# Paired high and low weight matmuls, interleaved step by step, and feature blocks by three narrow matmuls

**Profile.** One profiled execution on the slowest core, in us unless ns is written; L12 is line 12 of the kernel. 1 busy time (PEld: TensorE's weight loads), 2 busy tenths in 40 slices (PEclk: granted clock), 3 DMA queues, 4 the chain that ended last, 5 costly groups with the idle time before them and its releaser, 6 DMA issues.

```text
span 1865.6 us, 24850 instructions
## 1 busy us (share of the span) xinstructions
PE 1778.4 (95%) x9667; PEld 1532.9 (82%) x9667; DVE 1181.3 (63%) x1305; ACT 856.7 (46%) x1033; POOL 80.3 (4%) x130
## 2 busy tenths in 40 slices
PE   8999999989999999999789999999998799989998
PEld 7888899877888888887678888987886687878887
DVE  5666797645766666666756666765557473566665
ACT  5444657644434443435434343654335434444433
POOL 0000001310000000001000000001000000000000
PEclk9999999989999999999699999999999899999999
DMA  7655464324555555644224555463552264445552
GB/s 235 199 181 182 148 191 137 113 87 139 189 194 185 174 179 182 194 152 147 68 68 150 188 190 176 147 203 130 186 181 91 91 203 156 160 140 186 194 188 90
DMA packets 212801, 298.28 MB, mean 160 GB/s; under 512 B 12341, under 2 KB 168570, under 8 KB 212730
## 3 DMA queue, kind: packets, MB, share of 16 engines
q1 hardware_dynamic: 212730, 297.30, 48.8%
HBM read 296.21 MB, written 1.05 MB: 159 GB/s over the span
## 4 chain that ended last, share of the span: by engine, by line
PE 88%; DVE 5%; ACT 4%; issue 2%; POOL 1%; DMA 0%; POOLq 0%; DVEq 0%; ACTq 0%
PE PS L383 25%; PE PS L389 13%; PE PS L316 12%; PE PS L317 11%; PE PS L318 11%; PE PS L374 2%; PE PS L376 2%; PE PS L375 2%; PE PS L655 2%; ACT whi L300 1%; DVE wlo L305 1%; PE PS L824 1%; DVE x_sb L586 1%; ACT xn L597 0%; PE PS L1191 0%
## 5 line engine op out<-in xcount | busy, mean ns | idle before, releaser
L305 DVE TENSOR_TENSOR wlo<-raw,whi 128x2048 fp32r<-128x2048 f32 (+1 forms) x284 | 642.3, 2264 | 227.5 <-ACT whi L300 226.9
L300 ACT ACTIVATE whi<-raw 128x2048 fp32r<-128x2048 f32 (+1 forms) x284 | 536.3, 1890 | 453.1 <-PE PS L389 334.6
L383 PE MATMUL PS<-XT,whi 128*128 128x512 f32 x2016 | 504.5, 393 | 2.2 <-DVE XT L639 2.2
L383 PEld LDWEIGHTS PS<-XT,whi 128*128 128x128 f32 x2016 | 366.9, 189 | 70.7 <-issue 2.6
L389 PEld LDWEIGHTS PS<-XT,wlo 128*128 128x128 f32 x2016 | 274.4, 190 | 19.2
L389 PE MATMUL PS<-XT,wlo 128*128 128x256 f32 x2016 | 280.3, 282 | 0.0
L316 PE MATMUL PS<-whi,aTh 128*128 128x512 f32 x400 | 156.2, 391 | 0.0
L317 PE MATMUL PS<-wlo,aTh 128*128 128x512 f32 x400 | 156.2, 391 | 0.0
L318 PE MATMUL PS<-whi,aTl 128*128 128x512 f32 x400 | 155.6, 389 | 0.0
L316 PE MATMUL PS<-whi,XT 128*128 128x512 f32 (+2 forms) x384 | 152.6, 397 | 1.3 <-ACT V L1723 1.1
L318 PE MATMUL PS<-whi,XT 128*128 128x512 f32 (+2 forms) x384 | 148.5, 387 | 0.0
(11 more groups left out here) (356 smaller groups left out, 2229.1 us busy)
## 6 DMA issues: line engine op xcount, KB each, us to landing
raw<-in_w_in SPq DMA_DIRECT2D x112, 512.0 KB, 4.5
raw<-in_ffn_w_gate SPq DMA_DIRECT2D x88, 512.0 KB, 4.5
raw<-in_ffn_w_up SPq DMA_DIRECT2D x88, 512.0 KB, 4.4
raw<-in_ffn_w_down SPq DMA_DIRECT2D x88, 512.0 KB, 4.1
raw<-in_ssm_w_in SPq DMA_DIRECT2D x48, 512.0 KB, 4.5
raw<-in_w_ffn_in SPq DMA_DIRECT2D x44, 512.0 KB, 4.2
raw<-in_w_ffn_out SPq DMA_DIRECT2D x22, 512.0 KB, 4.1
raw<-in_ssm_w_out SPq DMA_DIRECT2D x16, 512.0 KB, 4.0
```

What stands on the lines that cost most here:

```text
L300: act.activation(whi[s][:, 0:size], raw[s][:, 0:size], ACT.Copy).then_inc(hi_done, 1)
L305: dve.tensor_tensor(wlo[s][:, 0:size], raw[s][:, 0:size], whi[s][:, 0:size].bitcast(FP32), ALU.subtract).then_inc(lo_done, 1)
L383: return pe.matmul(o, whi[n % SLOTS][:, sl], XT[:, k, :, :].rearrange("p a n -> p (a n)"), start=(k == 0), stop=False)
```

**Starting point.**

| | before |
|---|---|
| median of 3 runs | 1867.34 us (1862.88 to 1867.63) |
| profiled execution, its own time | 1867.34 us |
| its span | 1865.6 us |
| TensorE busy | 1778.4 us, 95% |
| VectorE busy | 1181.3 us, 63% |
| ScalarE busy | 856.7 us, 46% |
| mean granted TensorE clock | 0.974 |

**Reference program.**

```python
def swiglu(h, w_gate, w_up, w_down):
    return (jax.nn.silu(h @ w_gate) * (h @ w_up)) @ w_down

# third block, mixers on h = rmsnorm(x, g[0])
proj = h @ w_in[l]
(mq, mk, mv, mo, mi, mf, dq, dk, dv, rq, rk, rv, rg, gates) = split_in(proj)
hm = mlstm(...)                              # from mq, mk, mv, mi, mf
hd = diff_attention(dq, dk, dv, lam)         # queries and keys: dq, dk
hr = retention(rq, rk, rv)                   # queries and keys: rq, rk
y = gm * (hm @ w_mlstm_out[l]) + gd * (hd @ w_diff_out[l]) + gr * (hr @ w_ret_out[l])
```

**Patch.** A paired step now issues the 512-column matmul of the high weights and at once the 256-column matmul of the low weights, for each of the eight parts of the features. The wait for the low part of the weights stands ahead of the block, and the separate wait for the high part is gone. The 16 feature blocks of `dqk` and `rqk` go through `mul_features`: three matmuls of 256 columns, one PSUM bank for a block instead of two, and a ScalarE copy to `QK` instead of a VectorE sum of halves. The waits for free banks follow.

```diff
--- before.py
+++ after.py
@@ -308,9 +308,6 @@
         def wait_block(pe, n, it=0):
             pe.wait_ge(lo_done, n + 1 + SLOTS * it)
 
-        def wait_high(pe, n, it=0):
-            pe.wait_ge(hi_done, n + 1 + SLOTS * it)
-
         def mm3(pe, o, lh, ll, rh, rl, start, stop, **kw):
 
             pe.matmul(o, lh, rh, start=start, stop=False, **kw)
@@ -377,40 +374,30 @@
             m.then_inc(block_used, 1)
             return m
 
-        def high_by_both(pe, o, n, c, k):
-
-            sl = slice(k * 2 * P + c * P, k * 2 * P + (c + 1) * P)
-            return pe.matmul(o, whi[n % SLOTS][:, sl], XT[:, k, :, :].rearrange("p a n -> p (a n)"),
-                             start=(k == 0), stop=False)
-
-        def low_by_high(pe, o, n, c, k):
-
-            sl = slice(k * 2 * P + c * P, k * 2 * P + (c + 1) * P)
-            return pe.matmul(o[:, 0:SEQ], wlo[n % SLOTS][:, sl], XTh[:, k, :], start=False, stop=(k == KD - 1))
+        def mul_pair(pe, o, hi, lo, k):
+
+            pe.matmul(o, hi, XT[:, k, :, :].rearrange("p a n -> p (a n)"), start=(k == 0), stop=False)
+            return pe.matmul(o[:, 0:SEQ], lo, XTh[:, k, :], start=False, stop=(k == KD - 1))
 
         def mul_pairs(pe, n, banks, it=0):
 
-            wait_high(pe, n, it)
+            s = n % SLOTS
+            wait_block(pe, n, it)
             for c in range(2):
                 for k in range(KD):
-                    high_by_both(pe, banks[:, c, :], n, c, k)
-                if c == 0:
-                    wait_block(pe, n, it)
-                for k in range(KD):
-                    m = low_by_high(pe, banks[:, c, :], n, c, k)
+                    sl = slice(k * 2 * P + c * P, k * 2 * P + (c + 1) * P)
+                    m = mul_pair(pe, banks[:, c, :], whi[s][:, sl], wlo[s][:, sl], k)
             m.then_inc(block_used, 1)
 
         def mul_first_pairs(pe, n, norm, banks):
 
-            wait_high(pe, n)
+            s = n % SLOTS
+            wait_block(pe, n)
             for k in range(KD):
                 pe.wait_ge(*normed(norm, k))
                 for c in range(2):
-                    high_by_both(pe, banks[:, c, :], n, c, k)
-            wait_block(pe, n)
-            for c in range(2):
-                for k in range(KD):
-                    m = low_by_high(pe, banks[:, c, :], n, c, k)
+                    sl = slice(k * 2 * P + c * P, k * 2 * P + (c + 1) * P)
+                    m = mul_pair(pe, banks[:, c, :], whi[s][:, sl], wlo[s][:, sl], k)
             m.then_inc(block_used, 1)
 
         def mul_first_features(pe, n, norm, banks=psG):
@@ -1633,11 +1620,9 @@
 
 
             for i in range(8):
-                if i == 2:
+                if i == 4:
                     pe.wait_ge(B["yv"], 1)
-                if i >= 4:
-                    pe.wait_ge(B["fcp"], i - 3)
-                mul_pairs(pe, N["dqk"] + i, pair_banks(i))
+                mul_features(pe, N["dqk"] + i, PS[:, (4 + i) % 8, :])
             def diff_scores(h):
                 if h:
                     pe.wait_ge(B["dm"], h)
@@ -1648,7 +1633,7 @@
                 m.then_inc(B["ssq"], 1)
 
             for c in range(2):
-                pe.wait_ge(B["fcp"], 7 + c)
+                pe.wait_ge(B["fcp"], 6 + 2 * c)
                 chunk(pe, N["dv"] + 2 * c, c)
                 if c == 0:
                     pe.wait_ge(B["fcp"], 8)
@@ -1684,13 +1669,11 @@
 
 
             for i in range(8):
-                if i == 2:
+                if i == 4:
                     pe.wait_ge(B["yv"], 2)
-                if i >= 4:
-                    pe.wait_ge(B["fcp"], 8 + i - 3)
-                mul_pairs(pe, N["rqk"] + i, pair_banks(i))
+                mul_features(pe, N["rqk"] + i, PS[:, (4 + i) % 8, :])
             for c in range(2):
-                pe.wait_ge(B["fcp"], 15 + c)
+                pe.wait_ge(B["fcp"], 14 + 2 * c)
                 chunk(pe, N["rv"] + 2 * c, c)
             pe.wait_ge(B["fcp"], 16)
             pe.wait_ge(B["cp"], 6)
@@ -1737,19 +1720,13 @@
             for t in range(NT):
                 act.activation(ff_s[:, t, 0:width], banks[t], ACT.Square, accum_out=oss[:, i, t:t + 1]).then_inc(B["sq"], 1)
 
-        def pair_banks(i):
-            b = (4 + 2 * i) % 8
-            return PS[:, b:b + 2, :]
-
         def features_act(act, at, n):
-            hi_upto(act, at, n + 9)
-
-        def features_dve(dve, at, n):
             for i in range(8):
-                lo_upto(dve, at, n + i + 2)
-                dve.wait_ge(block_used, n + i + 1)
-                dve.tensor_reduce(out=QK[:, 2 * i:2 * i + 2, :], in_=pair_banks(i).rearrange("p c (h n) -> p c n h", h=2),
-                                  axis=AX.X, op=ALU.add).then_inc(B["fcp"], 1)
+                hi_upto(act, at, n + i + 2)
+                act.wait_ge(block_used, n + i + 1)
+                act.activation(QK[:, 2 * i:2 * i + 2, :], PS[:, (4 + i) % 8, :].rearrange("p (c n) -> p c n", c=2),
+                               ACT.Copy)\
+                   .then_inc(B["fcp"], 1)
 
         def b2_act(act, at):
             hi_upto(act, at, N["if"] + 2)
@@ -1995,7 +1972,6 @@
             dve.wait_ge(B["lam"], 2)
             own.link(dve.tensor_tensor(neglam[:, :], lsum[:, 1:2], lsum[:, 0:1], ALU.subtract))
             own.link(dve.tensor_scalar(neglam[:, :], neglam[:, :], -LAM_INIT, None, ALU.add))
-            features_dve(dve, at, N["dqk"])
             lo_upto(dve, at, N["dv"] + 5)
             for h in range(DH + 3):
                 if h >= 3:
@@ -2046,7 +2022,6 @@
             add_gated(dve, own, N["diff_out"] + 4, 6)
 
 
-            features_dve(dve, at, N["rqk"])
             lo_upto(dve, at, N["rv"] + 1)
             dve.wait_ge(B["rtab"], LH + 1)
             own.link(dve.scalar_tensor_tensor(out=rdec[:, :, :], in0=rdec[:, :, :], scalar=LD ** -0.5,
```

**Estimate beforehand.** TensorE, busy for 95% of the span, was taken to bound every stage touched. Feature blocks 2.8, exposed wait 1.2 and alternation 1.1 gave 5.1, rounded up to 5.7 us: 1873 us, range 1866 to 1884.

**After the run.** Slower: a run takes 0.66% more time than it did.

| | before | after |
|---|---|---|
| median | 1862.88 us (1861.83 to 1867.63, 5 runs) | 1877.07 us (1873.97 to 1878.78, 5 runs) |
| ratio, 95% interval | | 1.0066 [1.0049, 1.0084] |
| profiled execution, span | 1865.6 us | 1873.8 us |
| mean granted TensorE clock in it | 0.974 | 0.978 |
| TensorE busy | 1778.4 us | 1783.9 us |

The change made the kernel slower by 0.66%, about 12.3 us on 1862.88 by the ratio (9.1 to 15.6); the medians alone differ by 14.2 us. Runs of the kernel before lie near 1862 or, at granted clocks of 0.974 to 0.975, near 1867 us, and the profiled one is of the latter, so the two spans are not compared, but stretches at the same granted clock. VectorE is relieved by 19 us, and that bought nothing.

A forecast was written before the change was run, and what follows sets the result against it.

The forecast's parts named there:

- the rounding: At stage starts: small waits were allowed for by raising the sum from 5.1 to 5.7 us.
- strict alternation of widths in the 110 gated blocks: Gated blocks: going from narrow to wide costs about 0.03 us, mostly paid already; 0.01 us a block allowed, 1.1 us.
- Feature blocks by three narrow matmuls: 16 feature blocks: 48 narrow matmuls take 5.76 us against 5.59, 0.17 us more each, 2.8 us in all.
- The wait for the low part, ahead of a block: Free in the gated stages; at the second feature stage's start, block 1's low part comes late, exposing about 1.2 us.
- The relief of VectorE: Feature blocks: 16 VectorE sums become ScalarE copies, but neither engine holds TensorE there, so this returns nothing.
- The other side: Gated blocks: loss belongs to changes between groups of eight, vanishes in steady alternation; about 5 us back, near 1868 us.

**Why the kernel became slower, and where the prediction missed.**

The forecast was slower, with 1873 us as the likeliest time and a range of 1866 to 1884; 1877.07 us was measured, a ratio of 1.0066 [1.0049, 1.0084], or +12.3 us. The direction was right, and each term of the sum but the rounding shows in the runs, but the sizes were off: the sum came to +5.7 us, of which 4.0 were put on the feature blocks and only 1.1 on the gated ones. That the time came so near is partly luck. The forecast added to 1867.34 us, the median of three runs, and five runs gave 1862.88, from which the same sum leads to 1868.6 us. Of the sum, 0.6 us was rounding for small waits that no row stood for, and 16 times 0.17 us is 2.7, not 2.8.

- **Main cause: strict alternation of widths in the 110 gated blocks.** The prediction took from the old groups of eight that a block beginning after narrow work is 0.03 us longer, held this price to be mostly paid already, and allowed 0.01 us a block, 1.1 us. That term was mis-sized, though the upper end of the range allowed for a change of widths that costs more. A pair of one 512-column and one 256-column matmul takes 0.353 us in alternation and 0.349 us in groups of eight. A gate block takes 5.64 us instead of 5.56, an up block 5.65 instead of 5.59, the down block behind them 5.50 instead of 5.46, and a whole stage 192.9 us instead of 191.1 at the same granted clock of 0.99. With the alternation alone the kernel took 1868.48 us against 1862.12, +5.8 us (3.5 to 8.2). This interval overlaps that of the feature blocks below; that alternation is the larger part rests on the stages, 1.8 us in a single gated one against 4.5 us in the two feature stages together.
- **It is the change of width, in strict alternation.** With both matmuls made 512 columns wide, high and low weights still alternating, all steps came back to 0.2268 us (one run). With two wide and two narrow in turn the kernel took 1862.27 us against 1862.12, no difference clear of noise. So there is no fixed price on each change, as four times as many cost nothing more in sum. The wide steps do grow, from 0.229 us on average in groups of eight to 0.233 in groups of two and 0.236 in alternation; the narrow steps fall from 0.119 to 0.115, which offsets it, but are 0.117 in alternation, which does not. What in the engine does this stays open.
- **Feature blocks by three narrow matmuls.** Forecast: 0.17 us more for each of 16 blocks, 2.8 us. Narrow matmuls start every 0.120 us, so 48 take 5.76 us where the paired form took 5.59. Measured over eight blocks it is a little more: 46.38 us instead of 44.67 in the first feature stage, 0.21 us a block and 3.4 us for 16 blocks. With the feature blocks alone the kernel took 1866.54 us against 1862.12, +4.3 us (2.0 to 6.7), with the next term in it.
- **The wait for the low part, ahead of a block.** Forecast: nothing in the gated stages and 1.2 us once, at the start of the second feature stage. The trace shows 1.16 us there, and none in the gated stages; with two wide and two narrow in turn the early wait was there as well and nothing was lost. For the gated stages the forecast read the low part of a down block, which the change does not touch. In the same trace the low part begun next, at 579.28 us, is that of a gate block and ends 6.6 us ahead of it, so the conclusion holds.
- **The relief of VectorE.** Its 16 sums of halves went to ScalarE as copies. VectorE's busy time fell from 1181.3 to 1162.0 us, and TensorE waited neither for the sums before nor for the copies after, so nothing came back, as forecast.
- **The other side.** The prediction's counter-case was that the loss belongs to the change between groups of eight and vanishes in steady alternation, which would have left 1868 us. Steady alternation has the larger loss.

At the same granted clock the loss is larger than the whole time with the alternation alone shows: 1.8 us, as in the second gated stage, in each of five would be 9.0 us (an estimate), above that run's interval of 3.5 to 8.2. Part of it was given back by the clock. The third gated stage was granted 1.00 where the kernel before had 0.99, in the changed kernel and with the alternation alone, and grew by 1.0 us only. Whether that accounts for all of the difference isn't shown.

**What to carry to other kernels.**

When a stage has TensorE busy throughout, read the step from start to start, over a whole block, rather than the length of one record: in the kernel before, records of 393 ns and 282 ns hid steps of 0.23 and 0.12 us. In this kernel two products that read the same data in different widths were better issued in groups than strictly in turn, and groups of two were enough. Put neighbouring blocks into the sum as well: here the untouched down block grew too. And a price seen at the edge of a group doesn't tell what the steady mixture costs: one short run of the mixture does.

**What the runs showed of the hardware.**

At a granted clock of 1.00 (2.4 GHz) a 512-column matmul with its own weights starts 0.2268 us after another such one, and a 256-column one 0.120 us after another: half the columns take more than half the time. In every mixture measured the wide step is longer than 0.2268 us: 0.229 us on average in groups of eight, 0.233 in groups of two, 0.236 in strict alternation. In strict alternation three pairs took 1.06 us, where three times 0.2268 + 0.120 would be 1.04.

The Trainium skill, page "TensorE: Matmul & The Clock Gate", section "Back-to-back issue gap", gives 512 / 2.4 + 2.5, about 216 ns, as the gap of a single 512-column matmul and about 131 ns for sustained pairs of load and matmul. The traces here show 227 ns for the latter, and the measurement decides.
